# Layer-0 latent attention: key tiles in groups of three, with the modulations in a spare PSUM bank

## The diff under test

A group now has three tiles and its slot three banks (0 to 2 or 3 to 5), so there are two slots. A unit has six groups of three tiles and one of two. The exponential covers 1536 columns, or 1024 in the last group. The four buffers `pt` grow by half. The short group leaves the third bank of its slot free, and the modulations go there, in each unit: two blocks in units 0 to 11, one in units 12 to 23, where it was three in every second unit. Tiles 0 and 1 of a group share banks: their first halves lie in the slot's first bank and their second halves in the next; tile 2 has the third bank. The wait in front of the `woute` load still stands for the end of unit 11.

```diff
--- before.py
+++ after.py
@@ -248,11 +248,11 @@
 
             return next(turn) % n
 
-        def hold(b, wide=False, readers=1, by=None, at=0, told=True):
-
-
-            own = [b, b + 1] if wide else [b]
-            before = [last[x] for x in own if last[x]]
+        def hold(b, wide=False, readers=1, by=None, at=0, told=True, width=1):
+
+
+            own = list(range(b, b + (2 if wide else width)))
+            before = list(dict.fromkeys(last[x] for x in own if last[x]))
             nfull[b] += told
             if by is None:
                 nempty[b] += readers
@@ -1134,46 +1134,50 @@
             at_vector()
             mem.free(*names)
 
-        def latent_attention(units, beside, late, lag=2, npt=4, nslots=3):
+        def latent_attention(units, beside, late, lag=2, npt=4):
 
 
             W = 256
-            NG = NK0 // 256
-            pt = [mem.alloc("pt%d" % i, [2, 2, W], BF16) for i in range(npt)]
+            NT = NK0 // 128
+            pt = [mem.alloc("pt%d" % i, [6, W], BF16) for i in range(npt)]
             rt = [mem.alloc("rt%d" % i, [W], F32) for i in range(2)]
             late()
             base_pv, base_fin, base_rl, base_cp = hp_pv.n, hp_fin.n, hp_rl.n, cp_sum.n
-            turns, slot = [], itertools.count()
+            groups, hm = [], []
             for u, un in enumerate(units):
                 un["acc"] = hold(6 + u % 2, by=hp_fin, at=base_fin + u + 1, told=False)
-                for g in range(NG):
-                    turns.append((u, g, hold(2 * (next(slot) % nslots), wide=True)))
-                    if g == un["mods_at"] and un["mods"]:
-                        turns.append((u, None, hold(2 * (next(slot) % nslots), by=mod_add, at=un["mods"][-1] + 1, told=False)))
-            groups = [x for x in turns if x[1] is not None]
-
-            def la_scores(u, g, h):
+                for t0 in range(0, NT, 3):
+                    b = 3 * (len(groups) % 2)
+                    ts = list(range(t0, min(NT, t0 + 3)))
+                    groups.append((u, ts, hold(b, width=len(ts))))
+                hm.append(hold(b + 2, by=mod_add, at=un["mods"][-1] + 1, told=False))
+
+            def area(i, half):
+                return 4 + half if i == 2 else i + 2 * half
+
+            def la_scores(u, ts, h):
                 un = units[u]
-                if g == 0:
+                if ts[0] == 0:
                     for s_, k in un["ready"]:
                         T.wait_ge(s_, k)
                 room(h)
-                for i in range(2):
+                for i, t in enumerate(ts):
                     for half in range(2):
-                        ins = T.matmul(banks[h.b + i][:, W * half:W * half + W], un["k"](half, 2 * g + i), un["q"](half), start=True, stop=True)
+                        x = area(i, half)
+                        ins = T.matmul(banks[h.b + x // 2][:, W * (x % 2):W * (x % 2) + W], un["k"](half, t), un["q"](half), start=True, stop=True)
                 ins.then_inc(h.full, 1)
 
             def la_values(q):
-                u, g, h = groups[q]
+                u, ts, h = groups[q]
                 un = units[u]
                 acc = banks[un["acc"].b]
-                if g == 0:
+                if ts[0] == 0:
                     room(un["acc"])
                 T.wait_ge(h.empty, h.done)
-                for i in range(2):
+                for i, t in enumerate(ts):
                     for half in range(2):
-                        ins = T.matmul(acc[:, W * half:W * half + W], un["v"](2 * g + i, half), pt[q % npt][:, i, half, :],
-                                       start=(g == 0 and i == 0 and half == 0), stop=(g == NG - 1 and i == 1), skip_group_check=True)
+                        ins = T.matmul(acc[:, W * half:W * half + W], un["v"](t, half), pt[q % npt][:, area(i, half), :],
+                                       start=(t == 0 and half == 0), stop=(t == NT - 1), skip_group_check=True)
                 ins.then_inc(hp_pv.sem, hp_pv.one())
 
             def la_mods(ks, h):
@@ -1188,30 +1192,28 @@
                     ins.then_inc(mod_mm.sem, mod_mm.one())
 
             def la_tensor():
-                q = 0
-                for u, g, h in turns:
-                    if g is None:
-                        la_mods(units[u]["mods"], h)
-                        continue
-                    la_scores(u, g, h)
+                for q, (u, ts, h) in enumerate(groups):
+                    la_scores(u, ts, h)
+                    if ts[-1] == NT - 1:
+                        la_mods(units[u]["mods"], hm[u])
                     if q >= lag:
                         la_values(q - lag)
-                    q += 1
                 for q in range(len(groups) - lag, len(groups)):
                     la_values(q)
 
             def la_scalar():
-                for q, (u, g, h) in enumerate(groups):
+                for q, (u, ts, h) in enumerate(groups):
                     A.wait_ge(h.full, h.at)
                     if q >= npt:
                         A.wait_ge(hp_pv.sem, base_pv + q - npt + 1)
-                    A.activation(pt[q % npt][:].rearrange("p i h w -> p i (h w)"), ps[:, h.b:h.b + 2, :], AF.Exp, scale=units[u]["scale"]
-                                 ).then_inc(h.empty, 1)
+                    n = len(ts)
+                    A.activation(pt[q % npt][:, 0:2 * n, :].rearrange("p (b c) w -> p b (c w)", c=2), ps[:, h.b:h.b + n, :], AF.Exp,
+                                 scale=units[u]["scale"]).then_inc(h.empty, 1)
 
             def la_finish(u):
                 un, r_ = units[u], rt[u % 2]
                 acc = banks[un["acc"].b]
-                V.wait_ge(hp_pv.sem, base_pv + NG * (u + 1))
+                V.wait_ge(hp_pv.sem, base_pv + cdiv(NT, 3) * (u + 1))
                 if u >= 2:
                     V.wait_ge(hp_fin.sem, base_fin + u - 1)
                 V.tensor_copy(r_[0:64, :], acc[64:128, 0:W])
@@ -1223,15 +1225,13 @@
                 V.tensor_tensor(un["out"][64:128], acc[64:128, W:2 * W], r_[64:128, :], ALU.mult).then_inc(hp_fin.sem, hp_fin.one())
 
             def la_vector():
-                for u, g, h in turns:
-                    if g is None:
-                        V.wait_ge(mod_mm.sem, units[u]["mods"][-1] + 1)
-                        for j, k in enumerate(units[u]["mods"]):
-                            mod_dve(k, banks[h.b][:, 4 * j:4 * j + 4])
-                    elif g == 0 and u >= 1:
+                for u, un in enumerate(units):
+                    if u >= 1:
                         la_finish(u - 1)
-                    elif g == NG - 1:
-                        beside(u)
+                    V.wait_ge(mod_mm.sem, un["mods"][-1] + 1)
+                    for j, k in enumerate(un["mods"]):
+                        mod_dve(k, banks[hm[u].b][:, 4 * j:4 * j + 4])
+                    beside(u)
                 la_finish(len(units) - 1)
 
             la_tensor()
@@ -1937,7 +1937,7 @@
             for m in range(4):
                 for a in range(0, TS, 256):
                     units.append(dict(scale=scale, q=lambda half, m=m, a=a: q(m, half, a, a + 256), k=lambda half, t, m=m: k(m, half, t),
-                                      v=lambda t, half, m=m: v(m, t, half), out=out(m, a, a + 256), ready=[], mods=[], mods_at=6))
+                                      v=lambda t, half, m=m: v(m, t, half), out=out(m, a, a + 256), ready=[]))
             return units
 
         units = latent_units(lambda m, half, a, b: QaT[:, m, a:b],
@@ -1949,8 +1949,8 @@
         units[0]["ready"] = [(rp_done.sem, rp_done.n), (s_ones.sem, s_ones.n), (kaz_set.sem, 2)]
         units[12]["ready"] = [(hkb[-1][3].empty, hkb[-1][3].done), (hvb[18].empty, hvb[18].done), (hvb[15].empty, hvb[15].done),
                               (hkb[-1][2].empty, hkb[-1][2].done), (ld_kb.sem, ld_kb.n), (ld_kpe.sem, ld_kpe.n), (ld_qb.sem, ld_qb.n)]
-        for j in range(12):
-            units[2 * j]["mods"] = list(range(12 + 3 * j, 15 + 3 * j))
+        for u in range(24):
+            units[u]["mods"] = [12 + 2 * u, 13 + 2 * u] if u < 12 else [24 + u]
         pv0 = hp_pv.n
 
         def h2_part(c):
@@ -1973,7 +1973,7 @@
             again.append(mem.alloc("woute2", [8, 1024], BF16))
             for k in range(15, 36):
                 mod_load(k)
-            G.wait_ge(hp_pv.sem, pv0 + 12 * NK0 // 256)
+            G.wait_ge(hp_pv.sem, pv0 + 12 * cdiv(NK0 // 128, 3))
             G.dma_start(out=again[0][:], in_=d_woute).then_inc(ld_woe.sem, ld_woe.dma())
             for k in range(36, 48):
                 mod_load(k)
```

## What the kernel has to compute

```python
def softmax_attend(q, k, v, scale, ...):
    s = jnp.einsum('bqhgd,bthd->bhgqt', q, k, preferred_element_type=jnp.float32) * scale
    p = jax.nn.softmax(s, axis=-1)
    return jnp.einsum('bhgqt,bthd->bqhgd', p.astype(v.dtype), v)

def modulation(cond, w_mod, b_mod):
    m = jax.nn.silu(cond) @ w_mod + b_mod
    return jnp.split(m[..., None, :], 6, axis=-1)
...
    o = jnp.concatenate([o_a.reshape(B, T, -1), o_b.reshape(B, T, -1)], axis=-1) @ w_out
```

## Where the time went without the edit

| what | us |
|---|---|
| time, median of 3 runs (lowest to highest) | 1282.68 (1281.22 to 1283.67) |
| profiled execution, its own time | 1284.03 |
| span of the profiled core 7 (cores: 1275.4 to 1283.0) | 1283.0 |
| TensorE busy in the span | 1155.9 |
| ScalarE busy in the span | 744.2 |
| first score matmul of the stage starts | 286.6 |
| last score matmul of the stage starts | 515.7 |

### Profiler output for the unedited kernel

How to read it: one execution, slowest core, us unless ns; L and a number is a source line. 1 busy time by engine, 2 the same in 40 slices (tenths; PEclk the granted TensorE clock), 3 DMA queues, 4 the chain that set the end, 5 groups by cost and what they waited for, 6 DMA issues and landing times.

```text
span 1283.0 us, 26666 instructions; the slowest of 8 cores (1275.4 to 1283.0 us)
## 1 busy us (share of the span) xinstructions
PE 1155.9 (90%) x8436; PEld 737.8 (58%) x8436; DVE 713.0 (56%) x1292; ACT 744.2 (58%) x1236; POOL 183.4 (14%) x266
## 2 busy tenths in 40 slices
PE   2577888899999999999999999999769999988996
PEld 1234444558888888555555555556435554647885
DVE  1368466663445334486666611358658887436743
ACT  2356556569999999474434311368677766524431
POOL 2040422330001000100000001005201212001100
PEclk9997989999999999999999999999889999999999
DMA  9992404246354852465343072562205655819902
GB/s 177 174 204 51 125 16 125 63 94 127 72 100 79 138 100 51 71 103 95 65 66 55 12 128 45 89 132 60 54 2 83 99 91 93 136 46 152 151 17 67
DMA packets 37186, 115.70 MB, mean 90 GB/s; under 512 B 6080, under 2 KB 15840, under 8 KB 35904
## 3 DMA queue, kind: packets, MB, share of 16 engines
q0 software_dynamic: 22736, 86.43, 40.7%
q1 hardware_dynamic: 13904, 27.17, 7.1%
q10 hardware_dynamic: 416, 0.40, 0.1%
HBM read 188.69 MB, written 5.85 MB: 152 GB/s over the span
## 4 chain that ended last, share of the span: by engine, by line
PE 76%; DVE 9%; issue 6%; ACT 5%; DMA 3%; POOL 0%; DVEq 0%; ACTq 0%; POOLq 0%
PE ps L2076 19%; PE ps L2153 13%; PE ps L1175 8%; PE ps L1163 8%; PE ps L2489 5%; PE ps L1519 3%; PE ps L1415 3%; DMA w<-w_mod 3%; PE ps L1010 2%; PE ps L1022 2%; PE ps L685 2%; PE ps L2306 1%; PE ps L2249 1%; PE ps L462 1%; PE ps L1186 1%
## 5 line engine op out<-in xcount | busy, mean ns | idle before, releaser
L1208 ACT ACTIVATE pt<-ps 128x1024 bf16<-128x1024 f32 x240 | 221.6, 1105 | 9.2 <-PE ps L1163 9.0
L2076 PE MATMUL ps<-h2s,wup 128*128 128x385 bf16 (+3 forms) x1408 | 198.9, 302 | 5.4 <-DMA wup<-w_up_r 2.4
L2076 PEld LDWEIGHTS ps<-h2s,wup 128*128 128x128 bf16 x1408 | 137.6, 98 | 65.8 <-issue 7.3
L2089 ACT ACTIVATE ct<-ps,consts 128x384 f32<-128x384 f32 (+2 forms) x110 | 71.3, 649 | 137.7 <-PE ps L2076 99.6
L1058 ACT ACTIVATE pt<-ps 128x518 bf16<-128x518 f32 (+5 forms) x160 | 86.8, 568 | 40.3 <-PE ps L1022 39.6
L2114 DVE SCALAR_TENSOR_TENSOR ct<-ps,consts,ct 128x258 f32<-128x258 f32 (+3 forms) x110 | 64.9, 590 | 71.9 <-ACT ct L2089 71.8
L2153 PE MATMUL ps<-actT,wdn 128*128 128x384 bf16 (+1 forms) x528 | 98.9, 344 | 0.0
L2489 PE MATMUL ps<-h2p,wup 128*128 128x512 bf16 x352 | 89.6, 383 | 3.7 <-DVE ct L2511 3.1
L1998 POOL DMA_DIRECT2D wup<-w_up_r x66 | 35.7, 543 | 380.8 <-PE ps L2076 262.9
L455 ACT ACTIVATE sqr<-xTs 128x384 bf16<-128x384 f32 (+2 forms) x64 | 30.0, 470 | 101.4 <-DVE xTs L1376 101.3
L1376 DVE SCALAR_TENSOR_TENSOR xTs<-ps,mod,xTs 128x384 f32<-128x384 f32 (+2 forms) x64 | 35.1, 552 | 94.9 <-PE ps L2153 74.3
(11 more groups left out here) (294 smaller groups left out, 2158.6 us busy)
## 6 DMA issues: line engine op xcount, KB each, us to landing
wup<-w_up_r POOLq DMA_DIRECT2D x66, 512.0 KB, 5.5
wa<-w_mod POOLq DMA_DIRECT2D x36, 512.0 KB, 9.6
wdn<-w_down_r POOLq DMA_DIRECT2D x8, 704.0 KB, 9.6
wdx<-w_down_r POOLq DMA_DIRECT2D x8, 704.0 KB, 15.0
wm<-w_mod POOLq DMA_DIRECT2D x8, 512.0 KB, 15.9
woute<-w_out_e POOLq DMA_DIRECT2D x2, 2048.0 KB, 26.9
xTs<-xc SPq DMA_DIRECT2D x2, 1536.0 KB, 26.2
xab<-xc SPq DMA_DIRECT2D x4, 768.0 KB, 10.5
```

Of the source, the lines that this page charges most:

```text
L1208: A.activation(pt[q % npt][:].rearrange("p i h w -> p i (h w)"), ps[:, h.b:h.b + 2, :], AF.Exp, scale=units[u]["scale"]).then_inc(h.empty, 1)
L2076: ins = T.matmul(banks[h.b][:, 0:c1 - c0], wup[q % 4][:, kc, w0:w0 + 128], U["h"][:, kc, c0:c1], start=(kc == 0), stop=(kc == 7))
L2089: A.activation(ct[i % 4][:, 0:v1 - v0], banks[hg.b][:, s_:s_ + v1 - v0], AF.Identity, bias=cb[:, jj:jj + 1], scale=cw[:, jj, 1:2]).then_in ...
```

## A guess before measuring

TensorE, working in order, would stand for number 36's weights on the path that sets the end: +13 us with refilling and lower clock, less 5 us saved by the grouping, is +8 us, so 1291 us, range 1284 to 1297.

## Measured

New time over old: 1.0136, so slower.

The kernel with groups of three takes 1300.4 us against 1283.2 us before (medians of four runs): the ratio is 1.0136, 95% interval 1.0113 to 1.0159, or 17.2 us slower. The forecast was 1291 us, 1284 to 1297: the direction held, the time lies outside the range.

A forecast was written before the change was run, and what follows sets the result against it.

The forecast's parts named there:

- the new wait for number 36: Layer 0's latent stage, unit 12: TensorE stands 11 to 13 us for modulation weights queued behind woute, if the queue keeps order.
- 1 us for refilling the slots and a lower clock after the stop: After TensorE's stop in unit 12: refilling and perhaps a lower clock add 1 us.
- the saving of 5 us by fewer and wider exponentials: Layer 0's latent stage: seven exponentials a unit, six of 1536 columns; 24 units save about 5 us.
- two slots said to suffice: Latent stage's units: twelve matmuls (1.31 us) fit in the time of one exponential (1.34 us), so two slots are enough.
- a unit put at 9.37 us: Latent stage: ScalarE needs 8.96 us a unit, TensorE 9.3 us on average; with small stalls at the short group, 9.37 us.
- The prices in that step: Latent stage: 1536-column exponential 1.34 us on ScalarE; TensorE 80 x 0.109 = 8.72 us a unit plus 0.39 us a modulation.
- +13 - 5 = +8 us: Whole kernel: the stop with refilling and lower clock adds 13 us, the grouping saves 5 us, so 8 us slower.
- The other side that I named: Queue interleaves transfers: number 36 lands about 8 us after issue, stall 2 us, kernel 1279 us; faster by over 0.2%: 0.11.

## Review

### Why the prediction was right about the direction and wrong about the size

The main cause of the measured outcome is one stop of TensorE. The change spreads the modulations over all 24 units, so the 512 KB of weights number 36 are wanted in unit 12 and no longer in unit 16; GpSimd still queues them behind the 2 MB of woute, the output projection's weights, whose load has to wait for the end of unit 11. On the slowest profiled core TensorE stood 14.8 us for them, 10.5 to 15.1 us on the eight cores. With only the order of these loads turned round the kernel took 1283.7 us, 1.0014 of before (0.9989 to 1.0039) where it had been 1.0136; with only the modulations spread, and the old groups of two tiles kept, it took 1297.6 us, 1.0130 of before, with a stop of 14.2 us.

Point by point:

- The forecast said that the new wait for number 36 outweighs any saving, as the queue keeps its order. Right. The weights landed 20.0 us after woute's issue (17 to 19 forecast), and TensorE wanted them 5.2 us after it (6 forecast), so the stop was 14.8 us and not 11 to 13. The Trainium skill, DMA: Bandwidth & Descriptors, section Queues, rings and completion order, says that on one DMA engine descriptors are consumed in ring order. By that rule number 36 has to wait for its turn behind woute, and the trace agrees: woute landed at 423.5 us and number 36 at 426.4, 20.0 us after woute's issue.
- It allowed 1 us for refilling the slots and a lower clock after the stop. The granted clock stood at 0.50 until 5.6 us after work resumed, and the unit took 2.5 us more than the next.
- The step that failed most is the saving of 5 us by fewer and wider exponentials, with two slots said to suffice and a unit put at 9.37 us with small stalls at its short group. Nothing was saved: the units took 9.83 us (two modulations) and 9.43 us (one), a mean of 9.63, and before it was 9.57. That is 1.4 us lost in place of 5 us gained, 6.4 of the 10.7 us by which the terms fell short of the profiled core's; the stop and the low clock are the other 4.3. Within the 1.4 us the grouping by itself cost 3.8 us: so much slower are the units than those of the kernel that differs from it, loads turned round in both, only by pairs in three slots.
- The prices in that step were right: an exponential of 1536 columns occupied ScalarE for 1.34 us as forecast, and TensorE's own work in a unit with two modulations is 80 x 0.109 + 0.78 = 9.5 us. Wrong was the sentence that two slots suffice. ScalarE sets the pace in the full groups (1.34 us against TensorE's 1.31). At the end of the unit it is TensorE, with the modulations and a group of two tiles: there ScalarE idles 0.74 us. Its next exponential runs from 355.09 to 356.54 us, and the scores that need the same slot start only at 356.68 and take 0.81 us instead of 0.66. So each unit pays both differences. With pairs in three slots and the same modulations ScalarE idles 0.30 us, and the unit takes 9.57 us. That the number of slots does this, and not the width of the group or the short last group, is my reading of these waits; no run changes one without the others.
- My sum was +13 - 5 = +8 us. With measured terms it is 14.8 + 2.5 + 1.4 = 18.7 us for the profiled core; 17.2 us were measured between the medians. The stage itself grew by 18.0 us; the profiled core after began it 1.2 us earlier than the one before, a different core, so that their spans differ by 16.9 us. Why it began earlier is open.
- The other side that I named, a queue that interleaves and a stop of 2 us, did not happen.

Moving the modulations was also worth something by itself. With pairs, modulations spread and at the end of the unit, and the weights ahead of woute, the units took 9.57 and 9.36 us, a mean of 9.46 against 9.57 before, and the kernel 0.9991 of before (0.9978 to 1.0004). A saving of 0.1 us a unit, 2.4 us in all, is what the trace shows, and with the grouping's cost of 3.8 us it makes the 1.4 us lost; the time can't confirm it.

### What to carry to other kernels

When work moves earlier in a program, follow its operands back to the queue that loads them: a load that is late only by its place in the queue cost its whole wait plus the low clock after it here, 17.3 us on the profiled core, and two changed lines took the kernel from 1.0136 to 1.0014 of before. Before widening an instruction, count the buffers that are left for one engine to run ahead: groups of three in two slots instead of pairs in three saved 0.19 us of ScalarE's work in a unit with two modulations and added 0.44 us of its waiting. If two engines are within a few per cent of each other, add up the groups in which each is the slower one instead of comparing their totals.

### What the runs showed of the hardware that I had not expected

With groups of three and the modulations in every second unit TensorE stood once on every core for 1.3 to 3.3 us while a long transfer was under way, with no engine that released it. The DMA part of the slowest core's trace, in exactly the stretch of its stop (434.6 to 437.8 us: queue, kind: packets, MB, share):

```profile
q0 software_dynamic: 47, 0.42, 77.6%
q14 instruction: 2, 0.02, 3.0%
q8 instruction: 1, 0.02, 2.0%
```

Packets of instructions moved in it; from 430 to 434 us there had been none. The stop came at the same instruction on all eight cores, 4.0 us after the modulation loads in front of it were issued, which speaks for the place in the program as its cause. So a late fetch of instructions behind the weight transfers would explain it. The Trainium skill, Runtime: NRT & Kernel Launch, section Instruction fetch mechanics, says that each engine's sequencer fetches its next block of instructions by DMA while it executes the current one. Six of the eight cores had such packets in the stop. The two with the shortest stops, 1.3 us, had none, and the kernel before had no such stop with the same transfers under way. No run separates the fetch from other causes, so it stays argued. On the profiled core the stop and the half clock behind it cost 4.9 us.

The kernel with groups of three and the weights ahead of woute had a stop of 1.8 us without a releaser, on one core. No instruction packet moved in it, and the granted clock stayed at 1.00, so it need not be of the same kind.

The exponential's price was as the rows before suggested: 1536 columns occupy ScalarE for 1.34 us, 0.42 more than the 0.92 of 1024. The Trainium skill, ScalarE: Activation LUTs, section What ACT_TABLE_LOAD costs, gives 0.833 ns for each further element. Its 512 elements would be 0.43 us; the trace agrees with 0.42.
